# Leaving out TensorE's filler products in a four-layer transformer kernel

### What is the reference?

```python
def hier_moe(x, w_rg, b_rg, w_re, b_re, w_gate, w_up, w_down):
    ...
    for gi in range(MOE_GROUPS):
        e0 = gi * MOE_EPG
        wg = jnp.where(g_sel[:, None] == gi, w_grp, 0.0).astype(x.dtype)
        hg = (jax.nn.silu(jnp.einsum('td,edf->tef', xt, w_gate[e0:e0 + MOE_EPG]))
              * jnp.einsum('td,edf->tef', xt, w_up[e0:e0 + MOE_EPG]))
        y = y + jnp.einsum('tef,efd->td', hg * wg[..., None], w_down[e0:e0 + MOE_EPG])
    return y.reshape(B, S, D)

def second_block(x, c, ctx, ...):
    ...
        if kind == 0:
            y, y_c = _gqa_attention(h, h_c, ...)
        else:
            y = _fourier_mix(h, fourier_w_o[j])
    ...
        x = x + g1 * y
        x = x + g2 * _hier_moe(_modulate(x, norm_ffn[i], sh2, sc2), *moe_p)
```

### What was edited?

Every call of `warm_tensor` and the function itself are removed: in each router 2 products (first block) or 8 (second block) after the first tile's logits and 2 after the first ranks; 3 in each last slot's stage; 10 at the head of the Fourier mixer; 6 and 4 at the head of the sparse mixer. That is 60 products in one execution. Nothing else is changed.

```diff
                 last.then_inc(logits_done, 1)
-                if t == 0:
-                    warm_tensor(pe, pb[:, 0, :], 2 if ph.fn == FN1 else 8)
...
             nc.tensor.matmul(pb[:, 1, 0:NE], ones[:, :], m_a[:, 0, :], start=True, stop=False)
-            warm_tensor(pe, pa[:, 0, :], 2)
             pe.wait_ge(slots_counts, 2 * ph.moe + 1)
...
-        def warm_tensor(pe, bank, n):
-
-            for i in range(n):
-                nc.tensor.matmul(bank[:, 0:P], scaled[:, :], ident[:, :], start=True, stop=True)
...
                         if h and c == per - 1:
-                            warm_tensor(pe, pb[:, 1, :], 3)
                             wait_full(n_up + c)
...
             pe.wait_ge(f_loaded, 32)
-            warm_tensor(pe, pa[:, 0, :], 10)
...
-            warm_tensor(pe, pa[:, 0, :], 6)
             tile_tensor(pe, ph, X, 0)
...
-            warm_tensor(pe, pb[:, 1, :], 4)
             tile_tensor(pe, ph, X, 1)
```

### Where does the old version spend its time?

How to read it: one execution, slowest core, us unless ns; L and a number is a source line. 1 busy time by engine, 2 the same in 40 slices (tenths; PEclk the granted TensorE clock), 3 DMA queues, 4 the chain that set the end, 5 groups by cost and what they waited for, 6 DMA issues and landing times.

```text
span 1814.7 us, 22765 instructions
## 1 busy us (share of the span) xinstructions
PE 1481.4 (82%) x9912; PEld 706.9 (39%) x9912; DVE 456.7 (25%) x976; ACT 262.3 (14%) x553; POOL 81.0 (4%) x142
## 2 busy tenths in 40 slices
PE   9998787999998879999977866767799676666685
PEld 6654443865543434445522212222264222222221
DVE  2441111577411214865300100000143000000001
ACT  1420000137211101163100000000011000000000
POOL 2100000201000000111100000000000000000000
PEclk9999999999999889999988988888899888788788
DMA  8699999998799999596999999999989999999997
GB/s 305 241 354 425 426 427 422 349 400 336 278 402 410 417 426 396 217 411 250 386 430 430 430 431 429 431 431 427 419 352 405 430 430 431 430 431 430 430 426 291
DMA packets 116237, 708.95 MB, mean 391 GB/s; under 512 B 8392, under 2 KB 13496, under 8 KB 75168
## 3 DMA queue, kind: packets, MB, share of 16 engines
q1 hardware_dynamic: 110208, 697.13, 93.0%
q0 software_dynamic: 3680, 7.65, 1.2%
q10 hardware_dynamic: 2240, 2.57, 0.4%
HBM read 706.09 MB, written 1.05 MB: 390 GB/s over the span
## 4 chain that ended last, share of the span: by engine, by line
PE 50%; DMA 41%; DVE 4%; SPq 2%; issue 2%; ACT 1%; POOL 0%; DVEq 0%; ACTq 0%; POOLq 0%
DMA ring<-in_moe_w 18%; DMA work<-in_moe_w 12%; PE pb L877 8%; PE pa L913 7%; DMA ring<-in_moe_w_down 5%; PE acc L1626 3%; DMA mod<-in_moe_w 3%; PE acc L1009 3%; PE pb L853 3%; PE pa L933 3%; PE acc L1620 2%; PE acc L1526 2%; DMA work<-in_moe_w_down 2%; PE acc L1515 2%; DMA work<-in_moe_w_up 1%
## 5 line engine op out<-in xcount | busy, mean ns | idle before, releaser
L877 PE MATMUL pb<-ring,XT 128*32 128x256 f32 (+1 forms) x2400 | 313.3, 523 | 60.1 <-DMA ring<-in_moe_w 58.0
L913 PE MATMUL pa<-ring,work 128*32 128x512 f32 x944 | 207.5, 717 | 65.8 <-DMA ring<-in_moe_w 40.0
L877 PEld LDWEIGHTS pb<-ring,XT 128*32 128x32 f32 x2400 | 96.0, 116 | 211.8 <-issue 100.6
L877 PE MATMUL pb<-work,XT 128*32 128x512 f32 (+1 forms) x672 | 143.5, 559 | 37.6 <-DMA work<-in_moe_w 33.9
L1067 DVE TENSOR_TENSOR work<-work,pb 128x256 f32<-128x256 f32 (+1 forms) x32 | 17.8, 555 | 540.8 <-PE pb L877 443.3
L1009 PE MATMUL acc<-XT,work 128*128 128x512 f32 x256 | 118.5, 606 | 30.7 <-DVE XT L1086 19.4
L933 PE MATMUL pa<-work,HM 128*128 128x128 f32 x896 | 112.7, 287 | 18.2 <-issue 18.2
L933 PEld LDWEIGHTS pa<-work,HM 128*128 128x128 f32 x896 | 111.5, 203 | 33.3 <-issue 33.3
L1018 ACT COPY XT<-pa 128x512 f32<-128x512 f32 x32 | 18.8, 586 | 695.3 <-PE pa L933 688.4
L913 PEld LDWEIGHTS pa<-ring,work 128*32 128x32 f32 x944 | 46.5, 127 | 163.3 <-issue 68.1
L913 PE MATMUL pa<-work 128*32 128x512 f32 x256 | 80.1, 714 | 25.5 <-DMA work<-in_moe_w 21.6
(11 more groups left out here) (438 smaller groups left out, 1734.9 us busy)
## 6 DMA issues: line engine op xcount, KB each, us to landing
ring<-in_moe_w SPq DMA_DIRECT2D x134, 2048.0 KB
work<-in_moe_w SPq DMA_DIRECT2D x43, 2048.0 KB
ring<-in_moe_w_up SPq DMA_DIRECT2D x26, 2048.0 KB
ring<-in_moe_w_gate SPq DMA_DIRECT2D x25, 2048.0 KB
ring<-in_moe_w_down SPq DMA_DIRECT2D x23, 2048.0 KB
ring<-in_w_mod SPq DMA_DIRECT2D x40, 1024.0 KB
mod<-in_moe_w SPq DMA_DIRECT2D x13, 2048.0 KB
work<-in_moe_w_down SPq DMA_DIRECT2D x4, 2048.0 KB
```

What stands on the lines that cost most here:

```text
L877: last = nc.tensor.matmul(hbank[m][j * CAP:(j + 1) * CAP, :], m_xg[:, k, j * CAP:(j + 1) * CAP], slot_of(per * m + j // held)[:, at:at + f ...
L913: last = nc.tensor.matmul(pa[j * CAP:(j + 1) * CAP, h, :], m_ht[:, c, j * CAP:(j + 1) * CAP], slot_of(i)[:, at:at + 512], start=(c == 0), ...
```

### What were the times without the change?

| | |
|---|---|
| time, median of 3 runs | 1815.69 us (1814.25 to 1815.71) |
| the profiled execution: its time, its span | 1816.8 us, 1814.7 us |
| TensorE products (PE), busy | 1481.4 us, 82% of the span |
| VectorE (DVE), busy | 456.7 us, 25% |
| ScalarE (ACT), busy | 262.3 us, 14% |
| HBM read | 706.09 MB, 390 GB/s over the span |
| chain that ended last | PE 50%, DMA 41%, DVE 4%, all else 5% |
| mean granted TensorE clock | 0.917 of full speed |
| filler products (line 685) | 120 matmul records, two for each product |

### Did it help?

The edit hardly moved the run time (+0.48%).

Without fillers the kernel took 1825.81 us (median of 5 runs, 1823.8 to 1826.2) beside 1815.71 us before (5 runs, 1814.25 to 1818.01). The ratio of the compared runs is 1.0048, with a 95% interval of 1.0037 to 1.0059: 8.7 us slower by the ratio (6.7 to 10.7 us), 10.1 us by the two medians. The profiled execution took 1826.2 us, with a span of 1824.5 us.

A forecast was written before the change was run, and what follows sets the result against it. At the fillers TensorE has no ready work, so the waits ending after them and the granted clock were taken to decide. 1815.7 us less 1.4 us direct gain plus 4.7 us clock loss gave 1819 us, range 1814 to 1825 us.

The forecast's parts named there:

- nearly all fillers hide behind other waits: Behind most fillers stand VectorE's norms or a weight transfer, so nearly all of about 14 us of TensorE work is hidden.
- the removal itself gives 1.4 us: In the last slot's stage of the first block, three fillers, about 0.7 us, fall away twice: about 1.4 us gained.
- the clock falls in two or three of five places: Of Fourier mixer's head, two later routers, sparse mixer and end, two or three lose full clock: about 4.7 us lost.
- one fall costs 1.9 us: After a 3.7 us pause, 32 gather products took 5.44 us instead of 3.59 us: 1.9 us lost per fall.
- a loss counts in full: Mixers and routers feed a stretch where transfers wait for freed buffers, so the 4.7 us counts in full.

### Why was the prediction right about the way and wrong about the place and the size?

The main cause of the measured outcome: without fillers TensorE's granted clock fell from 1.00 (2.4 GHz) to 0.50 (1.2 GHz) in all four routers and stayed there for 6.8 to 13.7 us each. A router is the start of an expert layer: for each of two tiles of tokens TensorE computes logits, thin products of 36 columns, and then gathers the tokens for the experts. The kernel took 1825.81 us in place of 1815.71 us. With the routers' fillers put back alone it took 1813.37 us, beside 1816.01 us for the kernel before; with them left out alone, 1827.69 us.

The prediction said 1819 us, 3.3 us slower, because a lower clock would cost more than the removed products gave. The way was right; the rise by the ratio, 8.7 us, was more than double. On the 1815.69 us that the prediction started from, the ratio makes 1824.4 us, inside the stated 1814 to 1825 us; the median itself lies 0.8 us above it. That it lies inside is owed to a wide range and not to the sum, which had too few places and too small a price for each.

- **That nearly all fillers hide behind other waits.** Right for most. The fillers at the Fourier mixer's head were an exception that I didn't see. Before, the transform's first product began 5.79 us after the start of the third layer's last expert sum (1310.65 to 1316.44 us), and with all fillers gone 4.92 us after it (1317.91 to 1322.83 us), where it waited for VectorE alone. The ten fillers outlasted that wait by 0.87 us.
- **That the removal itself gives 1.4 us, in the last slots of the first two layers.** Right in sign, but with all fillers gone it can't be seen at those places (the end of the expert rounds): the last product there waits for its transfer, 0.93 us in the first layer and 1.49 us in the second. Leaving out all fillers outside the routers gave 2.7 us (0.9 to 4.5 us by the interval). The profiled execution of that kernel shows about 0.9 us of it at the Fourier mixer, and its expert rounds, from the first sum to the last, are 1.0 us shorter in the first layer (181.23 in place of 182.21 us) and 1.1 us in the second (188.91 in place of 190.00 us). What in those rounds gave it wasn't isolated.
- **That the clock falls in two or three of five places: the Fourier mixer's head, the two later routers, the sparse mixer, the end.** This step failed. I ranked the places by their longest pause and so left out the routers of the first two layers. Both of them fell, and their stretches got 2.8 and 4.0 us longer. The Fourier head, which I had counted with the longest pause of the five, kept its clock: its fillers had themselves stretched the gap, and a pause of only 1.20 us was left. The sparse mixer's clock fell for 3.4 us (0.50 from 325.3 to 328.7 us), but TensorE was no later behind the mixer than ahead of it. At the end the clock did fall, and the last eight sums took 4.37 us in place of 3.73 us. Neither of these two falls follows from the missing fillers there alone: with only the routers' fillers put back the clock stayed at 1.00 in both places in the profiled execution, and the last eight sums took 3.73 us.
- **That one fall costs 1.9 us.** Too small for a router, though right for the gather behind a pause in the expert rounds that it was taken from. There dense products follow, and two more falls of 3.4 us among the experts' dense products, one in either kernel, cost 1.6 and 1.7 us. In the routers the low clock lasted 6.8 to 13.7 us, and up to the experts' first product they took 2.8, 3.9, 5.1 and 3.6 us longer, 15.3 us together. That their thin products and further pauses kept the clock low is a guess; no run tries it. The whole stretches from a router to its first expert sum got 2.8, 4.0, 7.0 and 1.9 us longer; the fourth is the smallest because there the kernel before had lost 1.7 us to a fall behind its router, which the kernel after did not have.
- **That a loss counts in full.** Partly wrong: 5.39 us of lateness behind the second router had become 2.89 us at the end of its layer, and 10.87 us behind the third 7.26 us. The span was 9.8 us longer in the end. Which waits of the expert rounds gave the rest back was not tried by itself. Of what stayed, one sign is in the third router's stretch, 855 to 900 us: the transfers' share of time fell from 0.90 to 0.78, which fits buffers that are released later.

One rule can be read against this. The Trainium skill, "TensorE: Matmul & The Clock Gate", section "A second HAM failure mode: psum-queue depth-cycling", tells of a kernel in which TensorE rests very briefly but often between groups of products, and its clock swings between the two levels. The first router's trace agrees, with 0.44 us as its longest pause ahead of the fall. By that rule the routers of the first two layers belong in the sum, as the 2.8 and 3.9 us that they lost bear out. Whether the short pauses or the thin products bring the clock down here, no run separates.

The Trainium skill, "TensorE: Matmul & The Clock Gate", section "Terms", puts the loss at the time of low clock times the part of the clock that is missing. An estimate by it for the four routers would be half of 6.8, 10.3, 13.7 and 10.2 us, 20.5 us in all; the trace shows 15.3 us, less, and the measurement decides. Two things go that way: in the third router whole groups took 1.8 times as long and not twice (3.43 us in place of 1.92, 3.78 in place of 2.05), and TensorE's records leave 1.4 us of the four low windows uncovered. What the remainder is stays open.

### What carries over to other kernels?

Products that nobody reads can pay for themselves, but place by place: here those in the four routers were worth 12.3 us and those elsewhere cost 2.7 us, and a comparison of all with none shows only the difference. Candidates are places like these, where a dependent chain of thin products and short waits stands between dense stretches; judge a place by the clock in its windows, not by its longest pause. Here a filler had to stand ahead of the point where the clock falls: the two products behind it left the kernel at a ratio of 1.0046, those between the two tiles' logits at 1.0005. And a filler should not outlast the wait that it fills, as ten of them did by 0.87 us.

### What did the runs show of the hardware that had not been expected?

The clock fell in the first router although TensorE's records covered 5.19 of the 6.20 us ahead of it (5.64 us with fillers, where it stayed up), and with no pause longer than 0.44 us. TensorE's timeline of the kernel without fillers, with the fall at 113.7 us inside the second tile's logits:

```profile
107.83 1.06 PE L354 MATMUL pa<-ident,X 128*128 128x128 f32 x8 [0.30 <-PE acc L1617]
109.14 1.98 PE L654 MATMUL pa<-wr,XT 128*128 128x36 f32 x16 [0.24 <-ACT XT L370]
111.56 1.32 PE L354 MATMUL pb<-ident,X 128*128 128x128 f32 x8 [0.44 <-DVE X L486]
112.89 2.97 PE L654 MATMUL pa<-wr,XT 128*128 128x36 f32 x16
```

The same logits took 1.98 us for the first tile and 2.97 us for the second, which took 1.98 us as well in the kernel with fillers. After a fall the same code ran low for quite different lengths: the first router for 6.8 us in one kernel without router fillers and for 3.4 us in another, the third for 13.7 and 17.0 us. One execution with only the fillers ahead of the gather kept a full clock through its second router and lost it in the other three. A single profile therefore doesn't price one such place; the repeated times do.
